# Recurrence of a hybrid encoder layer: distances to the chunk's middle on GpSimd, chunk-edge differences on VectorE, scaled keys inside the head norm

## The edit

Five edits. The subtraction of the chunk's middle from `b_cum` (128 x 512, into `k_sc`) goes from VectorE to GpSimd, and the small differences `span` (128 x 32) go from GpSimd to VectorE. The far part of the query is formed behind `k_end` on GpSimd and not ahead of it. For even tiles from 4 on, the keys are multiplied in (`query_key`) behind the first of the three steps of the head norm, no longer behind the last. GpSimd's multiplication by the output gate waits until VectorE has written the padded queries of tile u + 1. ScalarE copies the transposed keys out ahead of the head norm's exponentials.

```diff
@@ GpSimd
-            def spans(u):
+            def distances(u):
                 pool.wait_ge(b_done, u + 1)
                 if u >= 2:
-                    pool.wait_ge(kfar_done, u - 1)
-                b3 = supers(b_cum[u % 2][:])
-                ends, mids = ...
-                nc.gpsimd.tensor_tensor(span[...], ends..., mids..., ALU.subtract).then_inc(fd_done, 1)
+                    pool.wait_ge(ks_done, u - 1)
+                b3 = chunks(b_cum[u % 2][:])
+                mid = b3[:, :, CHUNK // 2 if u % 2 else CHUNK // 2 - 1]
+                nc.gpsimd.tensor_tensor(chunks(k_sc[u % 2][:]), b3, mid.unsqueeze(2).to_broadcast([P, 2 * NSUP, CHUNK]),
+                                        ALU.subtract).then_inc(d1_done, 1)
...
             def query(u):
                 pool.wait_ge(e1_done, u + 1)
                 pool.wait_ge(sil_done, u // 2 + 1)
                 nc.gpsimd.tensor_tensor(q_sc[:], q_sc[:], hq[:, u // 2, :], ALU.mult).then_inc(qs_done, 1)
-                pool.wait_ge(qs_done, u + 1)
-                pool.wait_ge(fac_done, u + 1)
-                late = 1 - u % 2
-                nc.gpsimd.tensor_tensor(kq_far[:, :, late, :], ...).then_inc(qfar_done, 1)
...
+            def far_query(u):
+                late = 1 - u % 2
+                pool.wait_ge(qs_done, u + 1)
+                nc.gpsimd.tensor_tensor(kq_far[:, :, late, :], ...).then_inc(qfar_done, 1)
...
             for u in range(TILES - 1):
                 query(u + 1)
                 key_to_end(u + 1)
+                far_query(u + 1)
                 if u and u % 2 == 0:
+                    pool.wait_ge(qe_done, 2 * u + 4)
                     gate_outputs(u // 2 - 1)
                 if u + 2 < TILES:
-                    spans(u + 2)
+                    distances(u + 2)
@@ ScalarE
+                if u + 1 < TILES:
+                    keys_to_sbuf(u + 1)
                 if u and u % 2 == 0:
                     norm_exp(u // 2 - 1)
-                if u + 1 < TILES:
-                    keys_to_sbuf(u + 1)
@@ VectorE
             def cumulate(u):
...
                 dve.wait_ge(b_done, u + 1)
-                b3 = chunks(b[:])
-                mid = b3[:, :, CHUNK // 2 if u % 2 else CHUNK // 2 - 1]
-                tt(chunks(k_sc[u % 2][:]), b3, mid..., ALU.subtract).then_inc(d1_done, 1)
+                b3 = supers(b[:])
+                ends, mids = ...
+                tt(span[:, u % 2, :, :, :]..., ends..., mids..., ALU.subtract).then_inc(fd_done, 1)
-            def normalize(t):
+            def normalize(t, u=None):
                 dve.wait_ge(oy_done, t + 1)
                 link(stt(o_u[:], o_u[:], -0.5, o_ms[:], ALU.mult, ALU.mult))
+                if u is not None:
+                    query_key(u)
                 link(stt(o_rs[:], o_u[:], 1.5, o_rs[:], ALU.add, ALU.mult))
...
             for u in range(TILES):
                 t, odd = u // 2, u % 2
-                if odd and u + 1 < TILES:
+                if u == 1:
                     query_key(u + 1)
...
                 if not odd and t:
-                    normalize(t - 1)
+                    normalize(t - 1, u + 2 if u + 2 < TILES else None)
```

More of the change, by code:

```diff
@@ L322, in _ @@
             supers = lambda t: t.rearrange("p (n c) -> p n c", c=SUPER)
-            def spans(u):
+            chunks = lambda t: t.rearrange("p (n c) -> p n c", c=CHUNK)
+            def distances(u):
                 pool.wait_ge(b_done, u + 1)
                 if u >= 2:
-                    pool.wait_ge(kfar_done, u - 1)
-                b3 = supers(b_cum[u % 2][:])
[L330 to L333, removed]
+                    pool.wait_ge(ks_done, u - 1)
[3 more added lines that the diff above has]
+                                        ALU.subtract).then_inc(d1_done, 1)
             def query(u):
@@ L338, in query @@
                 nc.gpsimd.tensor_tensor(q_sc[:], q_sc[:], hq[:, u // 2, :], ALU.mult).then_inc(qs_done, 1)
-                pool.wait_ge(qs_done, u + 1)
-                pool.wait_ge(fac_done, u + 1)
-                late = 1 - u % 2
-                nc.gpsimd.tensor_tensor(kq_far[:, :, late, :], supers(q_sc[:])[:, :, CHUNK * late:CHUNK * (late + 1)],
-                                        far_q[:, u % 2, :].unsqueeze(2).to_broadcast([P, NSUP, CHUNK]), ALU.mult).then_inc(qfar_done, 1)
             def key_to_end(u):
@@ L355, in key_to_end @@
                                         .to_broadcast([P, 2 * NSUP, CHUNK]), ALU.mult).then_inc(ke_done, 1)
+            def far_query(u):
+                late = 1 - u % 2
+                pool.wait_ge(qs_done, u + 1)
+                nc.gpsimd.tensor_tensor(kq_far[:, :, late, :], supers(q_sc[:])[:, :, CHUNK * late:CHUNK * (late + 1)],
+                                        far_q[:, u % 2, :].unsqueeze(2).to_broadcast([P, NSUP, CHUNK]), ALU.mult).then_inc(qfar_done, 1)
             def gate_outputs(t):
@@ L364, in _ @@
             nc.gpsimd.memset(q_pad[0], 0.0).then_inc(pad_zeroed, 1)
-            spans(0)
+            distances(0)
             query(0)
             key_to_end(0)
+            far_query(0)
             pool.wait_ge(sil_done, HH)
@@ L373, in _ @@
             nc.gpsimd.memset(q_pad[1], 0.0).then_inc(pad_zeroed, 1)
-            spans(1)
+            distances(1)
             for u in range(TILES - 1):
@@ L1020, in cumulate @@
                 dve.wait_ge(b_done, u + 1)
-                b3 = chunks(b[:])
-                mid = b3[:, :, CHUNK // 2 if u % 2 else CHUNK // 2 - 1]
-                tt(chunks(k_sc[u % 2][:]), b3, mid.unsqueeze(2).to_broadcast([P, 2 * NSUP, CHUNK]), ALU.subtract).then_inc(d1_done, 1)
-            def normalize(t):
+                b3 = supers(b[:])
+                ends, mids = (b3[:, :, 0:33:32], b3[:, :, 16:49:32]) if u % 2 else (b3[:, :, 31:64:32], b3[:, :, 15:48:32])
+                shape = [P, NSUP, 2, 2]
+                tt(span[:, u % 2, :, :, :].rearrange("p e n m -> p n e m"), ends.unsqueeze(3).to_broadcast(shape),
+                   mids.unsqueeze(2).to_broadcast(shape), ALU.subtract).then_inc(fd_done, 1)
+            def normalize(t, u=None):
                 dve.wait_ge(oy_done, t + 1)
                 link(stt(o_u[:], o_u[:], -0.5, o_ms[:], ALU.mult, ALU.mult))
+                if u is not None:
+                    query_key(u)
                 link(stt(o_rs[:], o_u[:], 1.5, o_rs[:], ALU.add, ALU.mult))
```

## The computation

```python
def gated_scan_chunked(q, k, v, log_f):
    C = HGRN_CHUNK                       # 32
    b = jnp.cumsum(log_f, axis=3)        # within the chunk
    b_mid = b[:, :, :, C // 2 - 1:C // 2, :]
    b_last = b[:, :, :, C - 1:, :]
    scores = einsum('bhntd,bhnsd->bhnts', q * jnp.exp(b - b_mid), k * jnp.exp(b_mid - b))
    scores = jnp.where(lower, scores, 0.0)
    o_intra = einsum('bhnts,bhnse->bhnte', scores, v)
    contrib = einsum('bhnsd,bhnse->bhnde', k * jnp.exp(b_last - b), v)
    decay = jnp.exp(b_last[:, :, :, 0, :])
    # state = decay * state + contrib, chunk after chunk
    o_inter = einsum('bhntd,bhnde->bhnte', q * jnp.exp(b), states_in)
    return (o_intra + o_inter).reshape(B, H, S, Dv)

o = direction(f_fwd, lb[0], False) + direction(f_bwd, lb[1], True)
o = rmsnorm(o.transpose(0, 2, 1, 3), norm_g.reshape(HGRN_HEADS, HGRN_VAL_DIM))
o = o.reshape(B, S, HGRN_VW) * jax.nn.silu(g)
```

## Baseline

| | before |
|---|---|
| median of 3 executions | 1155.03 us (1154.86 to 1155.6) |
| profiled execution, its time / its span | 1154.56 us / 1152.7 us |
| TensorE matmul busy | 1142.7 us (99%) |
| VectorE busy | 621.3 us (54%) |
| ScalarE busy | 455.0 us (39%) |
| GpSimd busy | 82.2 us (7%) |
| granted TensorE clock | 0.999 |
| 620 to 640 us: TensorE / VectorE / ScalarE / GpSimd busy | 19.42 / 19.60 / 15.11 / 8.45 us |
| 640 to 660 us: TensorE / VectorE / ScalarE / GpSimd busy | 19.17 / 19.33 / 15.28 / 9.32 us |

### Its profile

How to read it: one execution, slowest core, us unless ns; L and a number is a source line. 1 busy time by engine, 2 the same in 40 slices (tenths; PEclk the granted TensorE clock), 3 DMA queues, 4 the chain that set the end, 5 groups by cost and what they waited for, 6 DMA issues and landing times.

```text
span 1152.7 us, 16038 instructions
## 1 busy us (share of the span) xinstructions
PE 1142.7 (99%) x6071; PEld 922.9 (80%) x6071; DVE 621.3 (54%) x776; ACT 455.0 (39%) x682; POOL 82.2 (7%) x74
## 2 busy tenths in 40 slices
PE   9999999999999999999999999999999999999997
PEld 7888888888888777666788788888888888888886
DVE  6755555553333685444588956655455555542223
ACT  6423223232222445555757655534423223232223
POOL 0000000000001120000044320020000000000000
PEclk9999999999999999999999999999999999999999
DMA  6332232233323341211131122423232232232221
GB/s 206 110 109 92 90 109 91 98 126 100 101 86 130 127 132 58 71 55 55 55 111 39 57 74 92 164 94 108 92 109 91 91 109 87 95 102 99 92 92 73
DMA packets 31679, 111.59 MB, mean 97 GB/s; under 512 B 3984, under 2 KB 5136, under 8 KB 31376
## 3 DMA queue, kind: packets, MB, share of 16 engines
q1 hardware_dynamic: 30192, 104.11, 27.2%
q10 hardware_dynamic: 1440, 6.82, 1.6%
HBM read 105.41 MB, written 4.19 MB: 95 GB/s over the span
## 4 chain that ended last, share of the span: by engine, by line
PE 95%; DVE 2%; issue 1%; ACT 1%; DMA 0%; POOL 0%; ACTq 0%; DVEq 0%; POOLq 0%
PE ps L1166 26%; PE ps L1168 26%; PE ps L1167 26%; PE ps L1202 3%; PE ps L1201 3%; PE ps L1200 3%; PE ps L1306 1%; PE ps L1317 1%; PE ps L1332 1%; DVE w_lo L766 0%; PE ps L1461 0%; DVE k_sc L766 0%; DMA raw<-up_dram 0%; PE ps L1437 0%; PE ps L1366 0%
## 5 line engine op out<-in xcount | busy, mean ns | idle before, releaser
L1166 PE MATMUL ps<-h_hi,w_hi 128*128 128x512 f32 x1024 | 407.1, 398 | 0.0
L1168 PE MATMUL ps<-h_hi,w_lo 128*128 128x512 f32 x1024 | 398.9, 390 | 0.0
L1167 PE MATMUL ps<-h_lo,w_hi 128*128 128x512 f32 x1024 | 398.8, 389 | 0.0
L766 DVE TENSOR_TENSOR w_lo<-raw,w_hi 128x1024 fp32r<-128x1024 f32 (+2 forms) x190 | 236.1, 1245 | 191.9 <-ACT w_hi L411 185.7
L411 ACT ACTIVATE w_hi<-raw 128x1024 fp32r<-128x1024 f32 (+1 forms) x182 | 196.2, 1080 | 173.0 <-PE ps L1168 96.0
L1166 PEld LDWEIGHTS ps<-h_hi,w_hi 128*128 128x128 f32 x1024 | 192.2, 188 | 55.0 <-issue 15.8
L1167 PEld LDWEIGHTS ps<-h_lo,w_hi 128*128 128x128 f32 x1024 | 192.3, 188 | 41.6 <-issue 2.9
L1168 PEld LDWEIGHTS ps<-h_hi,w_lo 128*128 128x128 f32 x1024 | 192.2, 188 | 40.4
L481 ACT ACTIVATE g_hi<-un 128x512 f32 (+1 forms) x44 | 27.8, 632 | 250.8 <-DVE un L766 250.8
L766 DVE TENSOR_TENSOR un<-ps,rs 128x512 f32<-128x512 f32 x44 | 30.4, 691 | 122.2 <-PE ps L1168 122.2
L1166 PE MATMUL ps<-g_hi,w_hi 128*128 128x512 f32 x176 | 68.5, 389 | 0.0
(11 more groups left out here) (241 smaller groups left out, 1188.0 us busy)
## 6 DMA issues: line engine op xcount, KB each, us to landing
raw<-up_dram SPq DMA_DIRECT2D x86, 512.0 KB, 3.2
raw<-proj_dram SPq DMA_DIRECT2D x26, 512.0 KB, 3.2
raw<-down_dram SPq DMA_DIRECT2D x16, 704.0 KB, 4.1
raw<-down_dram SPq DMA_DIRECT2D x22, 512.0 KB, 3.2
raw<-gates_dram SPq DMA_DIRECT2D x16, 512.0 KB, 3.2
raw<-branch_dram SPq DMA_DIRECT2D x8, 512.0 KB, 3.2
raw<-wout_dram SPq DMA_DIRECT2D x8, 512.0 KB, 3.2
x_spill_dram<-xT ACTq DMA_DIRECT2D x1, 2048.0 KB, 7.0
```

The source lines that it names most:

```text
L766: return V.tensor_tensor(out, a, b, op)
L1166: T.matmul(ps[:, bank, :], w_hi[:, slot, cols], moving_hi(j), start=start and j == 0, stop=False)
L1167: T.matmul(ps[:, bank, :], w_hi[:, slot, cols], moving_lo(j), start=False, stop=False)
L1168: ins = T.matmul(ps[:, bank, :], w_lo[:, slot, cols], moving_hi(j), start=False, stop=stop and j == tiles - 1)
```

## Forecast, written ahead of the run

The prediction took TensorE to bound the kernel, even inside the recurrence. Its terms: 1155.0 - 1.3 (waits for keys gone) + 0.5 (state scan) + 0.4 (tile 5) = 1154.6 us, range 1153.4 to 1157.0.

## On the chip

New time over old: 1.0018, so close to no change.

The changed kernel took 1156.66 us (median of 20 executions, 1155.95 to 1158.44), the kernel before beside it 1154.91 us (20 executions, 1154.51 to 1155.6). The ratio is 1.0018 with a 95% interval of 1.0011 to 1.0024: slower by 1.75 us. The profiled execution of the changed kernel took 1156.8 us, its span is 1155.0 us.

A forecast was written before the change was run, and what follows sets the result against it.

The forecast's parts named there:

- TensorE bounds, and has at most 1.3 us to give back: In the recurrence TensorE is busy 99% of the span, waiting only 0.58 and 0.72 us for even tiles' scaled keys.
- Keys of even tiles sooner, both waits for them gone, minus 1.3 us: Keys put ahead of the head norm's 1.67 us step come about 1.8 us sooner; TensorE's waits at tiles 4 and 6 go.
- The subtraction on GpSimd takes 1.25 us and the exponential ends near 629.5: Even tiles: the subtraction takes 1.25 us on GpSimd against 0.69 on VectorE, so the exponential ends some 0.6 us later.
- VectorE idles 1.2 us, saves 0.5 us, so all behind the norm is 0.7 us late: In the head norm VectorE idles about 1.2 us for the exponential; the smaller subtraction saves about 0.5 us.
- strongest rival: VectorE and GpSimd slow each other, over 1 us per tile pair; about 1158 us; slower by over 0.2% had chance 0.15.
- TensorE then waits 0.5 us, for the state scan of tile 3, and 0.4 us at tile 5: Tile 3's scan, moved to about 635.0, meets an earlier TensorE; the longer subtraction lies in tile 5's chain, plus 0.4 us.

## Review

### Why the prediction was wrong, and which of its steps held

The prediction was 1154.6 us, no change that counts; the changed kernel took 1156.66 us against 1154.91, slower by a factor of 1.0018 (1.0011 to 1.0024), inside the range given (1153.4 to 1157.0) but in a direction that was not forecast.

**The main cause.** The keys of the even tiles were moved into the head norm, where VectorE must wait for their exponential (1.06 us idle), and the mask of the preceding odd tile, VectorE's masked copy of its scores out of PSUM, stands behind the norm in VectorE's order. In this program TensorE may not write the next scores until that mask has emptied their PSUM banks, so it waited for the mask 1.08 and 1.77 us, where before it had waited for the scaled keys 0.58 and 0.72 us. Two runs show it from both sides: with the keys put back behind the norm and all else changed, the kernel took 1154.13 us (0.9994, 0.9985 to 1.0003), and with the keys left in the norm but the mask moved ahead of it, 1154.26 us (0.9997, 0.9988 to 1.0006). The key step's move alone, on the kernel before, cost 0.9 us (1155.60 against 1154.69; the interval, 0.9999 to 1.0017, just takes in no loss) and made the same two waits, 0.81 and 0.95 us. So every loss here goes through the key step's new place; about half of the 1.75 us comes with that place alone, and the rest only together with the other edits. At tile 6 the lateness reaches TensorE through the mask alone. At tile 4 the mask is only the first late result: with the mask moved ahead, TensorE waited there for the state scan (0.58 us) and the transposed keys (1.04 us) instead and gained nothing (12.67 us to tile 5, against 12.68).

**TensorE bounds, and has at most 1.3 us to give back.** The first half held: its busy time is 1142.7 us in both traces, and the difference is in its waits. Between 590 and 700 us it was busy 108.31 us before and 106.42 us after: 1.89 us less, against 1.75 us by the medians. The 1.3 us was too small. The idle time on a row counts from the drawn end of a matmul, which overlaps the next one in an unbroken stream (0.39 us long, started every 0.23 us). By starts, the stretches from tile 3 to 4 and from 5 to 6 became 0.92 and 1.22 us shorter (10.77 and 11.07 us, then 9.85 twice), 2.14 us together.

**Keys of even tiles sooner, both waits for them gone, minus 1.3 us.** Held, apart from that size. At tile 4 `k_end`, the product of the scaled keys that TensorE transposes, was ready at 632.42, TensorE came for it at 633.23, and neither 0.58 nor 0.72 us is left.

**The subtraction on GpSimd takes 1.25 us and the exponential ends near 629.5.** The duration was close (1.10 us), the end was at 630.00 (the whole recurrence began 0.67 us later in that trace). GpSimd started the subtraction 1.03 us after the scan had ended, since the product with the output gate was in front of it: that product, now held back until the padded queries, ran beside VectorE's scan and took 2.25 us instead of 1.29. The prediction passed over this edit.

**VectorE idles 1.2 us, saves 0.5 us, so all behind the norm is 0.7 us late.** The prediction's own rows give 0.9 us: the exponential was to end at 629.5, and the step that the keys then stand in front of had begun at 628.64. The mask of tile 3 was 1.59 us later, 0.92 without the later start. The parts were not as predicted, though. The idle time was 1.06 us, but nothing was saved at the even tiles: the small difference took 1.10 us, waiting for the same GpSimd product, where the large subtraction it replaced had taken 0.69. At the odd tile, with GpSimd free, it took 0.20. And the lateness adds up: VectorE's cycle from the mask of tile 3 to that of tile 5 went from 21.87 to 23.27 us, 1.4 us more; with the keys put back behind the norm it was 21.81. The prediction had such a growth only in its strongest rival, with waits for odd keys and states of three pairs and 1158 us; the growth came, but what TensorE waited for was the mask, at two tiles.

**TensorE then waits 0.5 us, for the state scan of tile 3, and 0.4 us at tile 5.** This is the step that failed: the cost of the late VectorE was put at 0.9 us, 0.5 and 0.4, and it was 3.7 us by starts, 1.87 at tile 4 (12.68 us to tile 5, before 10.81) and 1.84 at tile 6 (18.31 us to tile 7, before 16.47). Less the 2.14 us given back this is 1.57 us more. The prediction looked for the first late result of VectorE at the state scan and missed the mask, which comes earlier in the program of both engines: the wait at tile 4 was 1.08 us, with 0.43 us more for the transposed keys, and tile 6 was not counted at all, where the wait was the largest, 1.77 us. No wait came at tile 5. The longer subtraction did make VectorE wait longer for the odd keys, 1.25 us and not 0.30, but `k_end` was ready at 645.39 and TensorE came for it at 645.91. That is not only because TensorE was late itself: with the keys behind the norm it came at 644.21 and `k_end` had been ready at 643.73. With the mask moved ahead of the norm, the wait of 0.58 us for the state scan that had been predicted does appear.

**What the other parts do.** With the subtraction back on VectorE the changed kernel took 1155.54 us (1.0007, 0.9998 to 1.0016) and still waited 2.2 us for the mask, so the move of the subtraction to GpSimd is not the whole cause; it lengthened the idle time in the norm from 0.42 to 1.06 us. Without the wait that holds the output gate's product back it took 1158.13 us, or 1156.3 to 1156.9 in the three executions in which TensorE's clock stayed up, with the same idle time of 1.07 us: that product met other instructions of VectorE there and made those longer (two 64x512 products took 2.47 us together and not 1.39). How the difference between 0.9 us (the key step alone) and 1.75 us (all edits) is divided between the longer subtraction and that product is not settled: the intervals of the runs overlap. Nor is it shown that the edits other than the key step gain anything together: 1154.13 against 1154.80 us lies within its interval.

### What to carry to other kernels

Before an instruction is moved ahead in an in-order engine, ask whether it will have to wait in its new place, and list everything that stands behind that place and who waits for it, releases of buffers and PSUM banks too. The mask was not passed by the key step, it had stood behind both it and the norm all along. But the keys now came in time, and the mask, which frees the banks for the very same scores, was reached 6.02 us after the norm began, against 4.55 us with the keys behind the norm. An instruction that may have to wait should not stand in front of one whose inputs are long ready; putting the mask ahead of the waiting key step gave back the time that was lost (1154.26 us), although at one of the two tiles other late results took the mask's place. Where an engine sets the pace of a loop, a delay is not absorbed but added in every turn. And what a wait costs is read from the starts of the instructions around it, not from its idle time alone.

### What the runs showed of the hardware

**VectorE and GpSimd take turns.** GpSimd's 128x512 product with the output gate took 1.30 us with VectorE idle (at 688.23 in the changed kernel), and 2.25 us when started at 625.18 beside a VectorE scan that ran from 625.13 to 626.36: 0.95 us longer, where the scan had 1.18 us left. In the kernel before the product took 1.29 us too, but there VectorE's low-part subtraction beside it (128x1024) took 2.20 us, where the one at 634.18 took 1.21. VectorE's 128x32 difference, begun at 626.39 while that product still ran, took 1.10 us instead of 0.20. Where GpSimd ran the product earlier, VectorE's two 64x512 products beside it took 2.47 us instead of 1.39. The Trainium skill, "SBUF — State Buffer", section "Who interferes with whom", says that a VectorE instruction with two SBUF inputs contends with a GpSimd instruction that reads SBUF, and that the pair of ports is an exclusive lock; these durations agree with one of the two being held up until the other ends. So moving the subtraction to GpSimd freed VectorE of 0.49 us only at the odd tiles (0.20 us for the difference, 0.69 for the subtraction before); at the even tiles the difference took longer than the subtraction had.

**Behind a wait of 1.8 us TensorE's clock fell in one trace.** In the profiled execution of the kernel whose output gate's product was not held back, the matmuls slowed down and the granted clock fell about 1.6 us after the end of the wait of 1.78 us for the mask of tile 5. TensorE's stretches (us, PE busy and instructions, granted clock, DMA share, GB/s), and two of its matmuls:

```profile
655.00:660.00 5.00, 3.20 (x74) 0.97 0.00 0
660.00:662.00 2.00, 2.00 (x6) 0.50 0.28 72
662.00:664.00 2.00, 2.00 (x7) 0.73 0.52 199
664.00:666.00 2.00, 2.00 (x10) 1.00 0.00 0
...
659.44 0.41 PE L1175 MATMUL ps<-h_lo,w_hi 128*128 128x512 f32 x1
...
660.93 0.63 PE L1176 MATMUL ps<-h_hi,w_lo 128*128 128x512 f32 x1
```

A granted clock of 0.50 is 1.2 GHz, 1.00 is 2.4 GHz. At the lower level matmuls of 512 columns started every 0.43 us and not every 0.23; it lasted about 3.4 us of the trace, from 659.68 to 663.07, and cost about 1.6 us (8 intervals of 0.43 instead of 0.23 us); from tile 6 to tile 7 this kernel took 19.93 us, the changed kernel 18.31. Five of the eight executions of this kernel had a mean granted clock of 0.997 to 0.998 and took 1158.1 to 1158.6 us, the three with 0.999 took 1156.3 to 1156.9. Of the 20 executions of the changed kernel the five longest, 1157.6 to 1158.4 us, likewise had 0.997 or 0.998 and the other fifteen 0.999. The kernel before also has executions with 0.998, and they are not longer (1154.35 us), so a mean of 0.998 alone does not show such a fall; that the long executions of these two kernels had it is argued from their time and clock together. In the profiled execution of the changed kernel the wait was 1.77 us and the clock stayed at 1.00, so the same wait is not always followed by a fall. The 1.08 and 1.24 us waits at tile 4 in these two traces left the clock at 1.00.
